# A linear-attention scan: projections between the state products in two halves, in an accumulator bank of their own

## The chip, the cores and the metric

The kernel runs on one core of one Trainium2 chip. The metric is the device time of one execution in microseconds (us), the median of three runs. Five engines work side by side, each through its own list of instructions in order: TensorE (PE in the rows, its weight loads PEld), VectorE (DVE), ScalarE (ACT), GpSimd (POOL) and SyncE (SP), which issues the DMAs here. TensorE writes its products into eight accumulator banks of 128 x 512 numbers; a bank can be written again when its reader, VectorE or ScalarE, is done.

## The reference

A transformer block with gated linear attention and a short convolution, then 16 experts, then a second block. The change touches the first block's mixer alone:

```python
q, zf_f, zf_b, i, g, gate_b, gate_c, v = split_proj(h @ w_in_l)
o_hg, s_f, s_b = hgrn2_mix(q, i, zf_f, zf_b, g, lb_f, lb_b, s0_f, s0_b, hg_gain)
u = gate_c * v
y = dwconv3(u.reshape(b, grid_rows, GRID_W, SC_WIDTH), conv_l).reshape(b, t, SC_WIDTH)
y = gate_b * y
return jnp.concatenate([o_hg, y], axis=-1) @ w_out_l, s_f, s_b
```

`hgrn2_mix` runs a scan over the 512 tokens in 16 chunks of 32, once forward and once backward, with 4 heads of 128 x 128 state each:

```python
kv = jnp.einsum('bnjhd,bnjhv->bnhdv', k_end, v)
def step(s, inp):
    dec, kv_n = inp
    return dec[..., None] * s + kv_n, s
s_final, s_prev = lax.scan(step, s0, (decay, kv))
o_inter = jnp.einsum('bnihd,nbhdv->bnihv', q_dec, s_prev)
```

## The kernel before

The kernel is written engine by engine: `tensor`, `scalar`, `vector`, `gpsimd` and `sync` each list their instructions in order, and semaphores join them. `up(ins, name, key)` signals the end of an instruction, `wait_ge` waits for it. The order is written out by hand; no scheduler moves anything.

A projection (`project`) multiplies 1024 input features in 8 steps `k` into one bank. Each step is three products of 128 x 512 (`three`, L602 to L604: high part by high part, low by high, high by low), so a projection has 24. The weights have been divided into the two parts ahead of it, by ScalarE (`a_divide`, L380) and VectorE (`v_divide`, L386), in quarters; `weights(c, k, nk)` waits for the quarter.

`gla(d)` is one scan, `gla(0)` forward (the first), `gla(1)` backward (the second). In it `scan_products(2 * i)` (L807) computes the `kv` of two chunks into two banks, the eighth time of one chunk. VectorE updates the state with each (L2125, `("state", d, n)`), which frees that bank. `from_states(q)` (L821) multiplies four states with the queries and adds to banks 0 to 3; it waits for state 4q + 2. Between the pairs stand projections that the convolution needs: the four of gate c (`conv("c", j)`) in the first scan, the four of gate b in the second. Those of v stand between the scans.

`take` gives the next bank in turn, here of 4, 5, 6 and 7, and waits for that bank's last reader. `claim` asks for a certain bank. Both note who will read it next.

What VectorE does in a scan is a list of its own, which the projections' readers are part of:

```python
if d:
    v_divide(v, GATEB)
    convolved(0)
for i in range(16):
    ...
    if d == 0 and i in (4, 6, 8, 10):
        v_divide(v, VC_, [i // 2 - 2])
    if d and i in (1, 5, 9, 13):
        ...
        up(v.tensor_tensor(ymix[:, j, :], bank("cv", "b", j)[:, :], ymix[:, j, :], ALU.mult), "v_fill", "yb", j)
    if d and i in (1, 3, 6):
        convolved({1: 1, 3: 2, 6: 3}[i])
    if d and i in (5, 7, 9, 11):
        v_divide(v, WO, [(i - 5) // 2])
```

The state update of chunk `i` (up to 14) stands at the first "...", the wait for projection b `j = i // 4` at the second. So in the second scan the product with gate b (L2135) stands right behind states 1, 5, 9 and 13. `convolved` is two instructions (L2089, L2092). In the first scan ScalarE copies each projection of gate c out of its bank, and the gates of the second scan (`gates(1)` of ScalarE) stand behind the fourth copy. SyncE's loads of x for the output and of the first expert weights wait for the last `from_states` of the second scan, `("pe_inter", 1, 3)`.

Of the kernel before, what the change touches and what calls it, by code (L numbers as in the profile page):

```python
# [44 lines left out]
def build_program(nc, I, out):  # L45
    ctx = ExitStack()
    with ctx:
# [6 lines left out]
        def up(ins, name, *key):  # L54
            ins.then_inc(s[name], 1)
            count[name] = at[(name, *key)] = at[name] = count.get(name, 0) + 1
# [18 lines left out]
        banks = [ctx.enter_context(nc.psum_tensor(f"bank{i}", [P, 512], F32)) for i in range(8)]  # L75
# [59 lines left out]
        UH, UL = v3(memR(4096, M + 14336), 8), v3(memR(4096, XT_AT), 8)  # L135
# [16 lines left out]
        u, ymix = v3(mem(2048, M + 18432), 4), gA  # L152
# [178 lines left out]
        ZF, VI, ZB, QC, GC, GATEC, VC_, GATEB, WO = range(9)  # L331
# [227 lines left out]
        def tensor(pe):  # L559
            turn = {"order": list(range(8)), "i": 0}  # L560
# [14 lines left out]
            def claim(b, key, *reader):  # L575

                after(b)
                free[b], bank_of[key] = reader, b
                return banks[b]
# [33 lines left out]
                    ins = pe.transpose(o[:, m * n:m * n + m] if k == P else o[:, k * n:k * n + k], b, ident[0:k, 0:k])  # L613
                return ins

            def project(o, c, j, xh, xl, nk=8, m=128):

                wh, wl = tiles(c, nk)
                z = slice(128 * j, 128 * j + m)
                for k in range(nk):  # L620
                    weights(c, k, nk)
                    ins = three(o, wh[:, k, z], wl[:, k, z], xh[:, k, :], xl[:, k, :], k == 0, k == nk - 1)
                return ins
# [13 lines left out]
            o = take(("pt",), "v_pre", "pt")  # L637
# [70 lines left out]
            for k in range(8):  # L708
# [9 lines left out]
                for j in range(4):  # L718
                    z = slice(128 * j, 128 * j + 128)
                    ins = three(os_[j][:, :], wh[:, k, z], wl[:, k, z], UH[:, k, :], UL[:, k, :], k == 0, k == 7)  # L720
            up(ins, "pe_proj", "zf")
            turn["order"], turn["i"] = [0, 1, 2, 3], 0
            for t in range(2):
                pe.wait_ge(s["v_pre"], val("v_pre", "cn", t))
                for half in range(2):
                    o = take(("cf", t, half), "a_proj", "cf", t, half)
# [3 lines left out]
            o = take(("pt2",), "v_pre", "pt2")  # L730
            up(turn_blocks(o, [stage[:, i, :] for i in range(1, 5)]), "pe_pre", "pt2")
            turn["order"], turn["i"] = [4, 5, 6, 7], 0
            for t in range(4):
                o = take(("vtok", t), "a_proj", "vtok", t)
# [3 lines left out]
            for t in range(2):  # L738
                o = take(("vctx", t), "a_proj", "vctx", t)
# [3 lines left out]
            for h in range(4):  # L743
                o = take(("sigb", h), "a_proj", "sigb", h)
                up(project(o[:, :], ZB, h, UH, UL), "pe_proj", "sigb", h)
            ctx_state(1)
            for h in range(4):
                o = take(("q", h), "a_proj", "q", h)
                up(project(o[:, :], QC, h, UH, UL), "pe_proj", "q", h)
            for t in range(4):  # L750
                o = take(("gtok", t), "a_proj", "gtok", t)
# [10 lines left out]
                up(ins, "pe_ada", "rest")  # L762

            def conv(which, j):
                c = {"c": GATEC, "v": VC_, "b": GATEB}[which]
                reader = {"c": ("a_fill", "c", j), "v": ("v_fill", "u", j), "b": ("v_fill", "yb", j)}[which]
                o = take(("cv", which, j), *reader)
                up(project(o[:, :], c, j, UH, UL), "pe_fill", which, j)

            def gla(d):  # L770
                K = gK[d]
                pe.wait_ge(s["v_gla"], val("v_gla", "gates", d))
                for t in range(4):
                    o = take(("kt", d, t), "a_gla" if t % 2 else "v_gla", "kt", d, t)
                    up(turn_blocks(o, [K[:, h, 128 * t:128 * t + 128] for h in range(4)]), "pe_gla", "kt", d, t)

                def scored(t):
                    o = take(("sc", d, t), "v_gla", "sc", d, t)
                    z = slice(128 * t, 128 * t + 128)
                    for h in range(4):  # L780
                        ins = pe.matmul(o[:, 128 * h:128 * h + 128], gE[:, h, z], gD[:, h, z], start=True, stop=True)
                    up(ins, "pe_scores", d, t)

                scored(0)
                for t in range(4):
                    if t < 3:
                        scored(t + 1)
                    if d == 0:
                        after(t)
                        free[t] = ("v_mix" if t % 2 else "a_mix", "osb", t)  # L790
                    pe.wait_ge(s["v_gla"], val("v_gla", "sc", d, t))
                    for h in range(4):
                        ins = pe.matmul(banks[t][:, 128 * h:128 * h + 128], scT[t % 2][:, 128 * h:128 * h + 128],
                                        vtok[:, t, 128 * h:128 * h + 128], start=d == 0 and h == 0, stop=False,
                                        skip_group_check=True)
                    up(ins, "pe_gla", "o", d, t)
                def scan_products(i):

                    os_ = [(n_, take(("kv", d, n_), "state", d, n_)) for n_ in (i, i + 1) if n_ < 15]
                    if i == 0:  # L800
                        pe.wait_ge(s["v_gla"], val("v_gla", "kt", d, 2))
                        pe.wait_ge(s["a_gla"], val("a_gla", "kt", d, 3))
                    for h in range(4):
                        for n_, o in os_:
                            t, c = divmod(15 - n_ if d else n_, 4)
                            pp = slice(32 * c, 32 * c + 32)
                            ins = pe.matmul(o[:, 128 * h:128 * h + 128], gB[pp, t, 128 * h:128 * h + 128],  # L807
                                            vtok[pp, t, 128 * h:128 * h + 128], start=True, stop=True)
                    up(ins, "pe_scan", d, i)

                def from_states(q):

                    pe.wait_ge(s["state"], val("state", d, 4 * q + 2))
                    if q == 0:
                        pe.wait_ge(s["v_proj"], val("v_proj", "s0", d))
                    for h in range(4):
                        for i in range(4 * q, 4 * q + 4):
                            n = 15 - i if d else i
                            t, c = divmod(n, 4)
                            prev = Sring[:, (i - 1) % 7, h, :] if i else S0[:, d, h, :]  # L820
                            ins = pe.matmul(banks[t][32 * c:32 * c + 32, 128 * h:128 * h + 128],  # L821
                                            gD[:, h, 32 * n:32 * n + 32], prev, start=False, stop=False,
                                            skip_group_check=True)
                    up(ins, "pe_inter", d, q)

                for i in range(8):
                    scan_products(2 * i)
                    if i % 2 == 0:
                        conv("b" if d else "c", i // 2)
                    if i in (2, 4, 6, 7):  # L830
                        from_states((i - 1) // 2)

            ada_rest()
            gla(0)
# [30 lines left out]
            for t in range(4):  # L865
                o = take(("mix", t), "v_mix", "ml", t)
                pe.wait_ge(s["v_mix"], val("v_mix", "on", t))
                up(turn_blocks(o, [osb[:, t, 128 * h:128 * h + 128] for h in range(4)]), "pe_mix", "o", t)
            for t in range(4):
                pe.wait_ge(s[f"x{t // 2}"], 32)  # L870
                for half in range(2):
                    o = take(("xr", t, half), "a_mix", "xr", t, half)
# [5 lines left out]
            o = take(("brow",), "v_route", "brow")  # L878
            pe.wait_ge(s["small"], 64)
            pe.wait_ge(s["adaT"], val("adaT", "rest"))  # L880
            for k in range(8):
                ins = pe.matmul(o[:, 0:16], adaT[:, 24 + k, 0:1].to_broadcast([P, P]), WR[:, k, :], start=k == 0, stop=k == 7)
# [1943 lines left out]
```

## Time and profile before

| | us |
|---|---|
| median of three runs | 2161.07 (2160.69 to 2161.09) |
| profiled execution: span from the first to the last instruction | 2159.6 |
| its own time, with what lies around the span (as the median has it) | about 2161.1 |
| first scan, 213.2 to 252.1 | 38.9 |
| projections of v, 252.1 to 275.1 | 23.0 |
| second scan, 285.0 to 323.9 | 38.9 |

Times in the rows count from the span's start. A row of an engine in order of time has the start, the length, the engine, the line of the code, the operation and its tiles, how many records of that kind stand in a row (for TensorE a weight load and its product are two), and in brackets how long the engine stood idle before it and who ended that. Products overlap: the distance of two starts is what one costs, not its length. TensorE's clock is given as the share that was granted, over a stretch.

### The profile page before, as it was taken

To read this page: it belongs to the slowest core of one execution; us is meant where nothing else is said; L and a number is where in the kernel's file an instruction comes from. 1 tells how busy PE (TensorE), PEld (TensorE's weight loads), DVE (VectorE), ACT (ScalarE), POOL (GpSimd) and SP (SyncE) were. 2 spreads that over 40 slices of the span, in tenths; PEclk is the share of its full clock that TensorE was granted. 3 is DMA by queue.
4 is the path that set the end of the run, shared out by engine and by line. 5 is a ranking of instruction groups with operands and counts; after the bars stand their busy time and mean duration, and the time that the engine had idled before them with its cause. 6 is when DMAs were issued, how large, how long until landed. Compare 5 with 4: busy or idle time off the path is not lost.

```text
span 2159.6 us, 23580 instructions
## 1 busy us (share of the span) xinstructions
PE 2011.6 (93%) x9832; PEld 1255.7 (58%) x9832; DVE 921.3 (43%) x1484; ACT 568.8 (26%) x879; POOL 60.5 (3%) x107
## 2 busy tenths in 40 slices
PE   7999999899889899898989988998999999999998
PEld 5888777443333334242424324775588888888886
DVE  4665674320101111111101003777787656666555
ACT  5433313100000000000000002337535444334445
POOL 1000010000000000000000000004300000000000
PEclk9999999899999999999999999999999999999999
DMA  9462116699999999999999997141123232323231
GB/s 341 161 229 79 40 60 252 254 387 418 428 428 427 429 428 427 428 428 428 427 427 428 427 428 306 61 117 40 40 84 112 88 117 78 117 78 108 79 115 50
DMA packets 107802, 529.05 MB, mean 245 GB/s; under 512 B 15037, under 2 KB 43825, under 8 KB 82865
## 3 DMA queue, kind: packets, MB, share of 16 engines
q1 hardware_dynamic: 107697, 527.55, 61.2%
q8 instruction: 79, 1.29, 0.2%
q14 instruction: 26, 0.21, 0.0%
HBM read 525.43 MB, written 2.10 MB: 244 GB/s over the span
## 4 chain that ended last, share of the span: by engine, by line
PE 84%; DMA 6%; DVE 5%; issue 3%; ACT 2%; POOL 1%; SPq 0%; POOLq 0%; ACTq 0%; DVEq 0%
PE bank L999 22%; PE bank L602 14%; PE bank L603 14%; PE bank L604 14%; PE bank L1050 6%; DMA f<-in_w_gate_dram 5%; PE bank L960 3%; PE bank L973 3%; PE bank L613 2%; DMA f<-in_w_in_dram 1%; PE bank L1247 1%; PE bank L1138 1%; ACT high L1692 1%; PE bank L807 1%; DVE high L2302 1%
## 5 line engine op out<-in xcount | busy, mean ns | idle before, releaser
L999 PE MATMUL bank<-f,high 128*64 128x512 f32 x2048 | 469.3, 604 | 48.6 <-issue 31.6
L602 PE MATMUL bank<-r 128*128 128x512 f32 (+1 forms) x1016 | 403.4, 397 | 13.7 <-DVE high L2125 4.7
L603 PE MATMUL bank<-r 128*128 128x512 f32 (+1 forms) x1016 | 398.8, 393 | 0.0
L604 PE MATMUL bank<-r 128*128 128x512 f32 (+1 forms) x1016 | 398.3, 392 | 0.0
L999 PEld LDWEIGHTS bank<-f,high 128*64 128x64 f32 x2048 | 153.0, 138 | 335.1 <-issue 320.3
L2277 DVE SCALAR_TENSOR_TENSOR f<-bank,low,f 128x512 f32<-128x512 f32 x64 | 48.0, 750 | 505.7 <-PE bank L973 505.7
L1050 PE MATMUL bank<-f,high 128*64 128x512 f32 x1024 | 230.4, 608 | 18.8 <-issue 18.8
L1400 ACT ACTIVATE high<-bank 128x512 f32<-128x512 f32 (+2 forms) x93 | 51.4, 583 | 677.7 <-PE bank L613 335.8
L602 PEld LDWEIGHTS bank<-r 128*128 128x128 f32 (+1 forms) x1016 | 191.0, 188 | 65.8 <-issue 9.8
L603 PEld LDWEIGHTS bank<-r 128*128 128x128 f32 (+1 forms) x1016 | 191.2, 188 | 42.1 <-issue 1.7
L604 PEld LDWEIGHTS bank<-r 128*128 128x128 f32 (+1 forms) x1016 | 190.8, 188 | 41.8
L386 DVE TENSOR_TENSOR r<-f,r 128x1024 fp32r<-128x1024 f32 (+3 forms) x172 | 194.8, 1185 | 31.8 <-ACT r L380 31.7
L1050 PEld LDWEIGHTS bank<-f,high 128*64 128x64 f32 x1024 | 79.1, 140 | 164.4 <-issue 164.2
L380 ACT ACTIVATE r<-f 128x1024 fp32r<-128x1024 f32 (+3 forms) x172 | 164.0, 1018 | 27.7 <-DMA f<-in_w_in_dram 12.4
L602 PE MATMUL bank<-r,r 128*128 128x512 f32 (+1 forms) x400 | 149.9, 375 | 0.0
L604 PE MATMUL bank<-r,r 128*128 128x512 f32 (+1 forms) x400 | 149.2, 373 | 0.0
L603 PE MATMUL bank<-r,r 128*128 128x512 f32 (+1 forms) x400 | 149.1, 373 | 0.0
L2265 DVE TENSOR_SCALAR high<-bank,low 128x128 f32<-128x128 f32 x64 | 25.5, 408 | 218.0 <-PE bank L960 218.0
L1625 ACT ACTIVATE high<-bank 128x512 f32<-128x512 f32 x32 | 16.5, 602 | 308.6 <-PE bank L999 308.6
L2364 DVE SCALAR_TENSOR_TENSOR f<-high,low,f 128x511 f32<-128x511 f32 (+14 forms) x120 | 88.5, 738 | 3.0
L602 PEld LDWEIGHTS bank<-r,r 128*128 128x128 f32 x400 | 75.4, 188 | 16.1 <-issue 2.0
L604 PEld LDWEIGHTS bank<-r,r 128*128 128x128 f32 x400 | 75.4, 188 | 13.4
(360 smaller groups left out, 1734.4 us busy)
## 6 DMA issues: line engine op xcount, KB each, us to landing
f<-in_w_up_dram SPq DMA_DIRECT2D x64, 2048.0 KB, 21.7
f<-in_w_down_dram SPq DMA_DIRECT2D x64, 2048.0 KB, 21.4
f<-in_w_gate_dram SPq DMA_DIRECT2D x63, 2048.0 KB, 21.5
f<-in_w_in_dram SPq DMA_DIRECT2D x13, 2048.0 KB, 7.9
f<-in_w_up_dram SPq DMA_DIRECT2D x22, 1024.0 KB, 6.9
high<-in_w_ada_dram SPq DMA_DIRECT2D x32, 512.0 KB, 5.3
f<-in_w_ada_dram SPq DMA_DIRECT2D x4, 2048.0 KB, 15.3
f<-in_w_out_dram SPq DMA_DIRECT2D x4, 2048.0 KB, 7.8
```

The costliest lines, as they stand in the source:

```text
L380: up(a.activation(high_part(c)[:, z], whole(c)[:, z], ACT.Copy), "hi", c, i)
L386: up(v.tensor_tensor(low_part(c)[:, z], whole(c)[:, z], high_part(c)[:, z].bitcast(F32), ALU.subtract), "lo_v", c, i)
L602: pe.matmul(o, wh, xh, start=first, stop=False)
L603: pe.matmul(o, wl, xh, start=False, stop=False)
L604: return pe.matmul(o, wh, xl, start=False, stop=last)
L960: ins = pe.matmul(o, H2[:, t, 128 * k:128 * k + 128], Sp[i][:, t, :], start=t == 0, stop=t == 3)
L973: up(pe.matmul(o[:, :], ys[:, 128 * d:128 * d + 128], SgT[p % 2], start=True, stop=True), "pe_comb", p, d)
L999: ins = pe.matmul(o[64 * e:64 * e + 64, :], xsT[p % 2][:, 2 * k + r, 64 * e:64 * e + 64], ws[e](2048 * r + 512 * fc), start=k == 0 and r = ...
L1050: ins = pe.matmul(o[f][64 * e:64 * e + 64, :], hT[:, 4 * k + r, 64 * e:64 * e + 64], ws[e](1024 * r + 512 * f), start=k + r == 0, stop=k = ...
L1400: return a.activation(o, i, ACT.Copy)
L2277: up(v.scalar_tensor_tensor(out=XT[:, d, :], in0=bank("cb", p, d)[:, :], scalar=adaT[:, 40 + d, 0:1], in1=XT[:, d, :], op0=ALU.mult, op1=A ...
L2364: ins = v.scalar_tensor_tensor(out=CO[:, j, s_:], in0=CI[:, j, :T - s_], scalar=cw2[:, k:k + 1], in1=CO[:, j, s_:], op0=ALU.mult, op1=ALU.add)
```

## The change

The four projections of each scan are cut into two halves of four steps, 12 products each, and one half stands behind every pair of state products, where a whole one stood behind every second pair. They have bank 6 to themselves: the state products take banks 4, 5 and 7 in turn, and the turn begins anew at both ends of a scan. The signal that a projection is done (`pe_fill`) is sent behind its second half.

```diff
-            def project(o, c, j, xh, xl, nk=8, m=128):
+            def project(o, c, j, xh, xl, nk=8, m=128, ks=None):
...
-                for k in range(nk):
+                for k in ks or range(nk):
...
+            def conv_half(which, j, half):
+                c, reader = (GATEB, ("v_fill", "yb", j)) if which == "b" else (GATEC, ("a_fill", "c", j))
+                if half == 0:
+                    claim(6, ("cv", which, j), *reader)
+                ins = project(banks[6][:, :], c, j, UH, UL, ks=range(4 * half, 4 * half + 4))
+                if half:
+                    up(ins, "pe_fill", which, j)
...
+                turn["order"], turn["i"] = [4, 5, 7], 0
                 for i in range(8):
                     scan_products(2 * i)
-                    if i % 2 == 0:
-                        conv("b" if d else "c", i // 2)
+                    conv_half("b" if d else "c", i // 2, i % 2)
                     if i in (2, 4, 6, 7):
                         from_states((i - 1) // 2)
+                turn["order"], turn["i"] = [4, 5, 6, 7], 0
```

On TensorE, the start of the second scan before the change, up to the first `from_states` (L807 is a product of a pair, shown where it waits; L602 the first product of a projection or of a quarter of its weights; L821 the first of `from_states`):

```order
L807 MATMUL bank4<-high,f_26880_2048 128x128 [waits s_v_gla,s_a_gla]
...
L602 MATMUL bank6<-r_39168_4096,r_12288_4096 128x512 [waits s_lo_v,s_v_gla]
...
L807 MATMUL bank7<-high,f_26880_2048 128x128 [waits s_state,s_v_gla]
...
L807 MATMUL bank5<-high,f_26880_2048 128x128 [waits s_v_fill,s_state]
...
L602 MATMUL bank7<-r_39168_4096,r_12288_4096 128x512 [waits s_state]
...
L821 MATMUL bank3<-high,f_28928_2048 32x128 [waits s_v_proj,s_state]
```

The same place of the changed kernel (L814 is the pair's product there, L828 that of `from_states`):

```order
L814 MATMUL bank4<-high,f_26880_2048 128x128 [waits s_v_gla,s_a_gla]
...
L602 MATMUL bank6<-r_39168_4096,r_12288_4096 128x512 [waits s_lo_v,s_v_gla]
...
L814 MATMUL bank7<-high,f_26880_2048 128x128 [waits s_state,s_v_gla]
...
L602 MATMUL bank6<-r_39168_4096,r_12288_4096 128x512 [waits s_lo_v]
...
L814 MATMUL bank5<-high,f_26880_2048 128x128 [waits s_state]
...
L602 MATMUL bank6<-r_39168_4096,r_12288_4096 128x512 [waits s_v_fill]
...
L828 MATMUL bank3<-high,f_28928_2048 32x128 [waits s_v_proj,s_state]
```

Before, the whole first projection stood ahead of the second pair, and the second projection waited for a state, whose bank it took over. Now half of the first projection stands behind the second pair; the third pair (bank 5 and bank 4) waits for states 1 and 2, and the second projection for the reader of the first (s_v_fill).

On VectorE, the same stretch before the change, from state 0 to state 2 (each update is four instructions, one for each head):

```order
L2125 SCALAR_TENSOR_TENSOR high<-high,low,bank4 128x128 [waits s_pe_scan,s_pe_inter]
L2125 SCALAR_TENSOR_TENSOR high<-high,low,bank4 128x128 x3
L2125 SCALAR_TENSOR_TENSOR high<-high,low,bank5 128x128 [waits s_pe_scan,s_pe_inter,s_state]
L2125 SCALAR_TENSOR_TENSOR high<-high,low,bank5 128x128 x3
L2135 TENSOR_TENSOR f_24832_2048<-bank6,f_24832_2048 128x512 [waits s_v_fill,s_pe_fill]
L2089 SCALAR_TENSOR_TENSOR f_24832_2048<-high,low,f_24832_2048 128x8x63 [waits s_a_fill,s_v_fill]
L2092 SCALAR_TENSOR_TENSOR f_24832_2048<-high,low,f_24832_2048 128x8x63 [waits s_v_fill]
L2125 SCALAR_TENSOR_TENSOR high<-high,low,bank7 128x128 [waits s_pe_scan,s_pe_inter,s_state]
```

And of the changed kernel:

```order
L2133 SCALAR_TENSOR_TENSOR high<-high,low,bank5 128x128 [waits s_pe_scan,s_pe_inter,s_state]
L2133 SCALAR_TENSOR_TENSOR high<-high,low,bank5 128x128 x3
L2143 TENSOR_TENSOR f_24832_2048<-bank6,f_24832_2048 128x512 [waits s_v_fill,s_pe_fill]
L2097 SCALAR_TENSOR_TENSOR f_24832_2048<-high,low,f_24832_2048 128x8x63 [waits s_a_fill,s_v_fill]
L2100 SCALAR_TENSOR_TENSOR f_24832_2048<-high,low,f_24832_2048 128x8x63 [waits s_v_fill]
L2133 SCALAR_TENSOR_TENSOR high<-high,low,bank7 128x128 [waits s_pe_scan,s_pe_inter,s_state]
```

Nothing has moved on VectorE but the line numbers, by 8: the product that reads a projection (s_pe_fill) still stands ahead of state 2.

## Rows read from the trace of the kernel before

**Rows 1.** the page: span, busy time of the engines, the last chain by engine

```profile
span 2159.6 us, 23580 instructions
...
PE 2011.6 (93%) x9832; PEld 1255.7 (58%) x9832; DVE 921.3 (43%) x1484; ACT 568.8 (26%) x879; POOL 60.5 (3%) x107
...
PE 84%; DMA 6%; DVE 5%; issue 3%; ACT 2%; POOL 1%; SPq 0%; POOLq 0%; ACTq 0%; DVEq 0%
```

**Rows 2.** busy time by stage; behind the last comma clock, DMA share, GB/s

```profile
213.20:252.10 38.90, 35.65 (x346) 28.39 (x345) 21.03 (x64) 9.24 (x12) 0.00 (x0) 0.98 0.11 38
...
285.00:323.90 38.90, 34.85 (x346) 27.86 (x345) 32.51 (x79) 6.31 (x8) 5.61 (x4) 1.00 0.09 29
...
407.30:1380.00 972.70, 884.45 (x4015) 357.64 (x4016) 148.34 (x229) 67.91 (x116) 0.00 (x0) 0.98 0.95 402
```

**Rows 3.** TensorE in order of time, second scan: start, length, engine, line, idle before

```profile
284.99 1.16 PE L807 MATMUL bank<-high,f 32*128 32x128 f32 x16
286.08 0.50 PE L602 MATMUL bank<-r 128*128 128x512 f32 x1
...
291.83 2.10 PE L807 MATMUL bank<-high,f 32*128 32x128 f32 x32
295.14 0.50 PE L602 MATMUL bank<-r 128*128 128x512 f32 x1 [1.21 <-DVE high L2125]
...
304.40 0.50 PE L602 MATMUL bank<-r 128*128 128x512 f32 x1 [0.76 <-DVE high L2125]
...
320.40 1.15 PE L807 MATMUL bank<-high,f 32*128 32x128 f32 x8
322.87 1.08 PE L821 MATMUL bank<-high,f 128*32 128x128 f32 x32 [1.31 <-DVE high L2125]
```

**Rows 4.** VectorE in order of time, the second scan

```profile
289.70 2.28 DVE L2125 SCALAR_TENSOR_TENSOR high<-high,low,bank 128x128 f32<-128x128 f32 x8
291.93 0.69 DVE L2135 TENSOR_TENSOR f<-bank,f 128x512 f32<-128x512 f32 x1
292.54 0.73 DVE L2089 SCALAR_TENSOR_TENSOR f<-high,low,f 128x504 f32<-128x504 f32 x1
293.31 0.74 DVE L2092 SCALAR_TENSOR_TENSOR f<-high,low,f 128x504 f32<-128x504 f32 x1
...
301.01 0.69 DVE L2135 TENSOR_TENSOR f<-bank,f 128x512 f32<-128x512 f32 x1 [1.14 <-PE bank L604]
301.62 1.22 DVE L386 TENSOR_TENSOR r<-f,r 128x1024 fp32r<-128x1024 f32 x1
```

**Rows 5.** TensorE in order of time, the first scan

```profile
222.53 0.50 PE L602 MATMUL bank<-r 128*128 128x512 f32 x1 [0.45 <-DVE high L2125]
...
229.29 1.72 PE L807 MATMUL bank<-high,f 32*128 32x128 f32 x32
231.74 0.50 PE L602 MATMUL bank<-r 128*128 128x512 f32 x1 [0.73 <-DVE high L2125]
...
250.22 1.92 PE L821 MATMUL bank<-high,f 128*32 128x128 f32 x32 [1.31 <-DVE high L2125]
```

**Rows 6.** TensorE around the last product of each scan, with its clock

```profile
246.80:250.20 3.40, 2.11 (x41) 1.00 0.68 195
250.20:253.90 3.70, 3.68 (x37) 0.54 1.00 382
...
322.80:326.50 3.70, 3.63 (x43) 1.00 1.05 402
```

**Rows 7.** ScalarE, then VectorE, between the scans

```profile
249.01 1.28 ACT L1503 ACT_TABLE_LOAD   x1 [1.56 <-PE bank L807]
...
266.26 2.29 DVE L2045 TENSOR_TENSOR high<-f,low 128x2048 f32<-128x2048 f32 x1
...
275.31 0.69 DVE L2083 TENSOR_TENSOR high<-bank,high 128x512 f32<-128x512 f32 x1 [4.86 <-PE bank L604]
```

**Rows 8.** what the DMA queue waited for, 300 to 340 us

```profile
SPq L476 <- PE bank L821: 1.7, 1, 1.7
```

More of the change, by code:

```diff
@@ L764, in conv @@
             def conv(which, j):
-                c = {"c": GATEC, "v": VC_, "b": GATEB}[which]
-                reader = {"c": ("a_fill", "c", j), "v": ("v_fill", "u", j), "b": ("v_fill", "yb", j)}[which]
+                c, reader = VC_, ("v_fill", "u", j)
                 o = take(("cv", which, j), *reader)
                 up(project(o[:, :], c, j, UH, UL), "pe_fill", which, j)
+            def conv_half(which, j, half):
[5 more added lines that the diff above has]
+                    up(ins, "pe_fill", which, j)
             def gla(d):
```

## The prediction

> **What bounds the kernel now.** I read the page first, then the busy time by stage, then each engine in order of time through the two scans. On the page TensorE is busy 93% of a span of 2159.6 us and holds 84% of the chain that ended last [rows 1]. So the question for each edit is what it does to TensorE's order, and what TensorE waits for there. The changed code covers two stretches of equal length: the first scan, 213.2 to 252.1, and the second, 285.0 to 323.9, each 38.9 us [rows 2]. Vector work differs: 21.0 us in the first, 32.5 us in the second [rows 2]. That is the number to keep in mind. In the first scan VectorE has 18 us to spare, in the second 6.
>
> In both scans TensorE waits four times for a state update (L2125). In the second it waits 1.21, 0.76, the like once more and 1.31 us [rows 3], 38.9 - 34.85 = 4.0 in all [rows 2]; in the first 0.45, 0.73, the like once more and 1.31 [rows 5], 38.9 - 35.65 = 3.25 in all [rows 2]. These 7.3 us are all that the change can win from waits. The last one stands before `from_states(3)`: TensorE issues the single product of state 14 (L807, 1.15 us), and can then only wait for that state.
>
> **Durations.** In the second scan, from start to start [rows 3]: one lone pair of state products takes 286.08 - 284.99 = 1.09; two pairs back to back 2.10, or 1.72 behind `from_states` [rows 5]; the lone last product 1.15; a projection from 286.08 to 291.83, 5.75; `from_states` 1.08, some 1.0 with its overlap. Check: 4 x 5.75 + (1.09 + 2.10 + 1.72 + 1.72 + 1.15) + 4 x 1.0 + 4.0 waiting = 38.8, against 38.9. On VectorE [rows 4]: a state update (291.93 - 289.70) / 2 = 1.12; the product with gate b (L2135) 0.61 from start to start; a `convolved` (L2089 and L2092) 1.43; a quarter of a division (L386) 1.22, less overlap 1.15.
>
> **First scan.** Nothing is added or removed, only cut. A half projection has no row. From below it is 5.75 / 2 = 2.88; from above a changed shape costs what separates a lone pair from one in a run, 1.09 - 0.86 = 0.23, so 3.11. I take 2.97, near the middle. TensorE's work is then 8 x 2.97 + 7 x 1.09 + 1.15 + 4 x 1.0 = 36.5, against 38.9 - 4.0 = 34.9 now: the cuts cost 1.6, 0.9 of it in the three runs of two pairs that are broken up (with 2.88 and 3.11 for a half: 0.9 and 2.7). Do waits stay? Each pair wants the state three before it (three banks instead of four). Between two pairs there are at least 2.97 us of projection, and two updates with one division take 2 x 1.12 + 1.15 = 3.4, inside the 4.06 of one step. The last state is covered by the last half: 1.12 against 2.97. No wait is left, and the scan takes 36.5 instead of 38.9: 2.4 less. Bank 6 is read by a ScalarE copy that ends well within the pair that follows, so its wait costs nothing.
>
> The clock adds to this. The last wait of the first scan is followed by a stretch of 3.7 us with a granted clock of 0.54, which is the 1.2 GHz level of the two [rows 6]; `from_states` takes 1.92 there against 1.08 in the second scan, where the clock stayed at 1.00 [rows 3, 5, 6]. Such a stretch costs 3.7 x 0.46 = 1.7 us, about half of it behind the scan. Ahead of it TensorE had been busy 2.11 of 3.40 us, with small products [rows 6]. Without that wait I expect it not to fall: another 0.85 less. First scan and what follows: 3.25 less. Bounds: 4 less, with the cheap cuts, and 0.4 less, with the dear ones and a clock that falls all the same.
>
> Does the gain pass through? TensorE goes on with `conv("v", j)`, and at 275.31 it is VectorE that waits for it, 4.86 us, long after its gates ended at 268.5 (266.26 + 2.29) [rows 7]. ScalarE will begin the gates behind its copy of the fourth projection, at 213.2 + 36.5 - 1.0 + 0.7 = 249.4, against 249.01 now [rows 7], so they come 0.4 late. The slack of 4.86 covers 0.4 + 3.25, and the whole 3.25 arrive at the second scan.
>
> **Second scan.** Here VectorE's own order, which the change leaves as it is, matters. Behind state 1 stands the product that reads projection b 0, then `convolved(1)`, then state 2 [rows 4]. Now projection b 0 is whole before the second pair, so VectorE goes straight on. With halves it is whole only behind the second pair, and state 2 is queued behind it. And TensorE's third pair (states 4 and 5) needs the bank of state 2. Projections 1, 2 and 3 repeat this at states 6, 10 and 14. So a wait of VectorE for TensorE is followed by one of TensorE for VectorE. In us from the first pair's start:
>
> State 0 comes at 4.71 + 1.12 = 5.83 (289.70 - 284.99 = 4.71, set by VectorE's GATEB division, not by the products), and the second pair, at TensorE by 4.06, needs its bank: wait 1.8. Pair to 6.94, half to 9.91. Then 0.1 to be seen, 0.61 + 1.43 + 1.12 on VectorE: 13.16, wait 3.25. Pair, half, `from_states`, pair, half: 22.3. Then 0.1 + 0.61 + 1.15 + 1.12: wait 3.0, to 25.3. The same round again to 34.4, wait 3.0, to 37.4. Pair, half, `from_states`, last product, half: 46.6. Then 0.1 + 0.61 + 1.12: wait 1.85, and `from_states(3)` ends at 49.4. Waits: 12.9 instead of 4.0. The scan takes 49.4 instead of 38.9, 10.5 more (bounds 9 and 12, by the prices of the cuts).
>
> **Behind it** nothing absorbs this. The output projection needs the last product with gate b, which at 47.3 is done before the scan ends. The queue's loads of x and of the first expert weights stand behind a wait for `from_states(3)` (L821) [rows 8], so they start as much later.
>
> **The clock in the second scan.** Five waits of 1.8 to 3.25 us stand there, each longer than the 1.31 behind which the clock once fell and once did not [rows 3, 5, 6]. From none to five stretches of 1.7 us are possible; of eight waits of now one brought a fall. I take one, since projections of near 3 us stand between. By the Trainium skill (TensorE: Matmul & The Clock Gate, A second HAM failure mode: psum-queue depth-cycling), short pauses between groups of products while the accumulator banks are cycled make the clock fall and rise again and again; the trace agrees in one of the two scans, with the 0.54. That would rather be the full 8.5 us than one stretch; it is the first rival.
>
> **Sum.** -3.25 + 10.5 + 1.7 = +8.95. The profiled execution has a span of 2159.6 us; the median of the runs, 2161.07, is 1.5 above it, for what lies around the span. 2159.6 + 8.95 + 1.5 = 2170.05; I say 2170.
>
> **Rivals.**
> 1. The clock falls at each of the five waits of the second scan: -3.25 + 10.5 + 8.5 = +15.75, so 2177. For it: the waits are longer than the one that brought a fall. Against it: the three waits before the last one in each scan brought none, and each new one is followed by some 3 us of dense work. Chance 0.12.
> 2. The delay is absorbed. Between 407 and 1380 us the DMA engines are busy 0.95 of the time at 402 GB/s [rows 2], so the experts' weights may set that stage's end and TensorE's late start cost nothing: 2161 or slightly under. Against it: their stream itself starts behind `from_states(3)` [rows 8]. It decides only if the queue gets its first weights before the scan's end, and it can't. Chance 0.05.
> 3. Faster: the second scan gains as the first does, 2.4 us each and the 0.85 of the clock, 2161.07 - 5.65 = 2155.4. This needs VectorE to reach state 2 before TensorE asks, that is the product with gate b must find its projection at once: it would have to be whole at 291.93, as now, or VectorE would need 3 us of slack at each of four places, against 6.4 us in the whole scan that lie at its waits. For it speaks only that the waits of now are met by this cut. Chance 0.03.
> 4. The change does nothing that can be measured, since gain and loss cancel: the loss would have to be some 3 instead of 10.5, with one of the four rounds held up and not all. Chance 0.05.
>
> **Chances and range.** Forecast 0.75 (its own range 2166 to 2174: none to two falls of the clock, bounds of the cuts). A measurement of this kernel tells about 0.2%, 4.3 us, from no change. Slower by more: 0.75 + 0.12 = 0.87. Within it: 0.05 + 0.05 = 0.10. Faster: 0.03. For 8 in 10 I leave out rivals 2 to 4 and half of rival 1: 2166 to 2176.
>
> **What the next profile would show.** First scan about 36.5 us, in which TensorE waits for no state update; no low clock at its end. Second scan about 49 us; before the pairs for states 4, 8 and 12 a wait of TensorE for a state update of some 3 us; on VectorE, a wait for TensorE before each product with gate b. I am wrong if VectorE doesn't wait there, if TensorE's pairs don't ask for the state behind it, or if the clock stays low for long.

## The result, and where the time went

The changed kernel takes 2174.64 us (median of 4 runs, 2171.36 to 2177.21), the kernel before 2160.88 (4 runs on the same chip). The ratio is 1.0066, with a 95% interval of 1.0055 to 1.0078: slower, by 13.8 us. The forecast was 9 us: the direction and the range of 2166 to 2176 held, but the time lies just above the 2166 to 2174 that the forecast gave itself for none to two falls of the clock. The profiled execution took 2172.74 us, its span 2171.0, 11.4 more than the span before.

The busy time by stage answers to [rows 2]. The columns behind each stretch are its length, busy time of TensorE, of its weight loads, of VectorE, ScalarE and GpSimd, then clock, DMA share, GB/s. The stretches are the first scan, the projections of v, the products ahead of the second scan, the second scan, and the experts:

```profile
212.50:249.10 36.60, 36.60 (x346) 28.42 (x345) 21.03 (x64) 6.50 (x9) 0.00 (x0) 1.00 0.01 1
249.10:271.30 22.20, 22.20 (x100) 18.03 (x97) 14.88 (x14) 14.23 (x15) 0.00 (x0) 1.00 0.27 96
271.30:281.20 9.90, 9.49 (x81) 9.01 (x79) 6.89 (x11) 2.41 (x4) 0.00 (x0) 1.00 0.58 213
281.20:337.00 55.80, 42.71 (x346) 32.94 (x346) 32.32 (x79) 6.33 (x9) 5.59 (x4) 0.88 0.03 10
...
420.30:1392.00 971.70, 886.12 (x4014) 358.60 (x4015) 148.67 (x229) 67.39 (x115) 0.00 (x0) 0.98 0.95 402
```

The first scan takes 36.6 us instead of 38.9, and TensorE is busy in all of it. The second takes 55.8 instead of 38.9, with TensorE busy for 42.7 and a mean clock of 0.88. Its first product starts 3.76 us earlier than before (281.23 against 284.99), and of these 0.75 were there before the first scan began (212.48 against 213.23 before), so 3.0 are the change's. It ends 12.9 us later.

TensorE in order of time through the second scan (start, length, engine, line, idle time before and its releaser), as in [rows 3]. L814 is a pair of state products, L602 the first product of a half, L828 `from_states`:

```profile
281.23 1.16 PE L814 MATMUL bank<-high,f 32*128 32x128 f32 x16
282.32 0.50 PE L602 MATMUL bank<-r 128*128 128x512 f32 x1
...
287.21 1.16 PE L814 MATMUL bank<-high,f 32*128 32x128 f32 x16 [1.86 <-DVE high L2133]
288.30 0.50 PE L602 MATMUL bank<-r 128*128 128x512 f32 x1
294.69 2.08 PE L814 MATMUL bank<-high,f 32*128 32x128 f32 x16 [3.34 <-DVE high L2133]
296.70 0.80 PE L602 MATMUL bank<-r 128*128 128x512 f32 x1
...
301.30 1.08 PE L828 MATMUL bank<-high,f 128*32 128x128 f32 x32
...
309.50 1.16 PE L814 MATMUL bank<-high,f 32*128 32x128 f32 x16 [3.04 <-DVE high L2133]
...
315.09 1.08 PE L828 MATMUL bank<-high,f 128*32 128x128 f32 x32
...
323.27 1.28 PE L814 MATMUL bank<-high,f 32*128 32x128 f32 x16 [3.04 <-DVE high L2133]
...
328.88 1.08 PE L828 MATMUL bank<-high,f 128*32 128x128 f32 x32
...
335.83 1.08 PE L828 MATMUL bank<-high,f 128*32 128x128 f32 x32 [1.81 <-DVE high L2133]
```

Five waits for a state update stand there: 1.86, 3.34, 3.04, 3.04 and 1.81, 13.1 us in all. VectorE shows the other side. Where [rows 4] had the product with gate b right behind state 1, it now waits for the projection each time (L2143; the two that are not shown are 5.13 and 6.44 us):

```profile
285.94 2.28 DVE L2133 SCALAR_TENSOR_TENSOR high<-high,low,bank 128x128 f32<-128x128 f32 x8
291.39 0.69 DVE L2143 TENSOR_TENSOR f<-bank,f 128x512 f32<-128x512 f32 x1 [3.17 <-PE bank L604]
291.99 0.73 DVE L2097 SCALAR_TENSOR_TENSOR f<-high,low,f 128x504 f32<-128x504 f32 x1
292.76 0.74 DVE L2100 SCALAR_TENSOR_TENSOR f<-high,low,f 128x504 f32<-128x504 f32 x1
293.42 2.28 DVE L2133 SCALAR_TENSOR_TENSOR high<-high,low,bank 128x128 f32<-128x128 f32 x8
...
306.49 0.69 DVE L2143 TENSOR_TENSOR f<-bank,f 128x512 f32<-128x512 f32 x1 [7.17 <-PE bank L604]
```

State 2 begins at 293.42, and 1.3 us later, at 294.69, TensorE goes on. The two engines take turns.

The rest is the clock. Granted clock behind the second, third and fourth wait, from the pair's start to `from_states` (length, TensorE busy, clock):

```profile
294.60:301.30 6.70, 6.61 (x28) 0.58 0.01 2
309.40:315.10 5.70, 5.60 (x30) 0.70 0.02 4
323.20:328.90 5.70, 5.63 (x32) 0.70 0.01 3
```

In each a stretch at the low level (1.2 GHz) is averaged with one at the high. From pair to `from_states` it is 6.61, 5.59 and 5.61 us, where the forecast's 1.09 + 2.97 are 4.06 (in the first scan a pair and a half take 4.07, from 216.56 to 220.63): 2.55, 1.53 and 1.55 lost, 5.6 in all. From its first product to the next stage's the second scan takes 55.6 us (281.23 to 336.84): 50.0 of work and waits, and 5.6 of low clock.

Behind the scan the delay holds: the experts' first large product starts at 423.6 instead of 410.9, their last at 1308.7 instead of 1296.2. 1.9 us come back at 1530 to 1560, in a stage of the second block, where the kernel before had a clock of 0.93 over 24 us and this one 1.00. These two rows are of the kernel before and the changed one:

```profile
1528.00:1552.00 24.00, 21.34 (x137) 0.93 0.10 30
```

```profile
1540.50:1564.50 24.00, 21.61 (x145) 1.00 0.18 62
```

### The profile page after: what moved, and what is told of

Same layout as the page of the kernel before. It is cut to its first block, busy times and chain, and to the rows that moved or that the text cites. A ratio compares the mean times of both kernels' runs of the same rounds, so it can differ in the third digit from the quotient of the medians.

```text
span 2171.0 us, 23580 instructions
## 1 busy us (share of the span) xinstructions
PE 2018.4 (93%) x9832; PEld 1259.3 (58%) x9832; DVE 921.3 (42%) x1484; ACT 568.6 (26%) x879; POOL 60.0 (3%) x107
## 4 chain that ended last, share of the span: by engine, by line
PE 83%; DMA 6%; DVE 6%; issue 3%; ACT 2%; SPq 0%; ACTq 0%; DVEq 0%
PE bank L1007 21%; PE bank L602 14%; PE bank L603 14%; PE bank L604 14%; PE bank L1058 6%; DMA f<-in_w_gate_dram 5%; PE bank L968 3%; PE bank L981 3%; PE bank L613 2%; PE bank L814 1%; DMA f<-in_w_in_dram 1%; DVE r L386 1%; PE bank L1146 1%; ACT high L1700 1%; DVE high L2310 1%
## 5 line engine op out<-in xcount | busy, mean ns | idle before, releaser
L602 PE MATMUL bank<-r 128*128 128x512 f32 (+1 forms) x1016 | 406.0, 400 | 9.1 <-DVE r L1953 2.7
L602 PEld LDWEIGHTS bank<-r 128*128 128x128 f32 (+1 forms) x1016 | 192.0, 189 | 61.2 <-issue 10.1
L602 PE MATMUL bank<-r,r 128*128 128x512 f32 (+1 forms) x400 | 150.0, 375 | 0.5 <-DVE r L2491 0.5
L602 PEld LDWEIGHTS bank<-r,r 128*128 128x128 f32 x400 | 75.4, 188 | 16.8 <-issue 2.9
```

The source lines that it names most:

```text
L602: pe.matmul(o, wh, xh, start=first, stop=False)
```

## The experiments

Theory: VectorE reaches state 2 only behind its product with gate b, whose projection now ends later; TensorE waits for that state, and these waits bring the clock down. Rivals: cutting or the three banks are dear in themselves; the clock falls for reasons of its own. The first four kernels shared 21 runs of the kernel before (median 2160.24), the last four 15 others (2160.56).

### One scan at a time

The halves and the own bank only where `d` is 0, and in the second kernel only where it is 1:

```diff
...
+                halves = d == 0
-                turn["order"], turn["i"] = [4, 5, 7], 0
+                turn["order"], turn["i"] = [4, 5, 7] if halves else [4, 5, 6, 7], 0
...
+                    if halves:
+                        conv_half("b" if d else "c", i // 2, i % 2)
+                    elif i % 2 == 0:
+                        conv("b" if d else "c", i // 2)
```

> Halves and a bank of their own in the first scan alone; the second scan stays as before the change. My theory (the first scan gains by the waits that go, the second loses because VectorE reaches state 2 only behind a projection that now ends later): first scan 36.6 us instead of 38.9 with no low clock at its end, second scan 38.9 us as before, 2161 - 3.8 = 2157.3 us (2156 to 2159). Rival A (cutting a projection and rotating three banks is dear in itself, in either scan): no gain, 2161 us or more. Rival B (the clock falls somewhere else instead, by chance): 2158 to 2161 us.

> Halves in the second scan alone. My theory: all of the loss is here. The first scan stays at 38.9 us, the second takes 49.4 us plus about 2.1 us for each stretch of low clock behind a wait, three such in the profile of the changed kernel: 2161 + 10.5 to 17 = 2171.5 to 2178 us, and the changed kernel's time plus 3.8. Rival A (cutting is dear in itself, alike in both scans): half of the changed kernel's loss, about 2168 us. Rival B (the second scan is late because it starts in another phase of the clock, after a shorter first scan): the second scan goes back towards 49 us with no stretch of low clock, 2171.5 us.

Measured: the first scan alone 2156.75 us, ratio 0.9980 (0.9971 to 0.9989), 3.5 us faster. The second alone 2177.82 us, ratio 1.0086 (1.0069 to 1.0102), 17.6 us slower. The two stages of the first kernel, first scan and second scan:

```profile
213.10:249.70 36.60, 36.60 (x345) 1.00 0.01 1
281.80:320.70 38.90, 34.86 (x346) 1.00 0.09 28
```

The two effects add up, -3.5 + 17.6 = 14.1, near the 13.8 of the whole change. The whole loss lies in the second scan, and cutting alone costs no more than the waits it removes: rival A falls. In the second kernel the second scan takes 57.4 us, with the same waits (1.84, 3.34, 3.04, 3.04, 1.81), so an earlier start isn't what brings the clock down either. It fell once more than in the changed kernel: the half between the 1.84 and the 3.34 us wait was already slow (length, TensorE busy, clock, DMA share, GB/s):

```profile
291.20:296.90 5.70, 5.69 (x28) 0.70 0.01 3
```

### VectorE's product behind two more states

```diff
-                    if d and i in (1, 5, 9, 13):
+                    if d and i in (3, 7, 11, 14):
                         j = i // 4
```

> The changed kernel, but VectorE's product with gate b stands behind states 3, 7, 11 and 14 instead of 1, 5, 9 and 13. Nothing is moved on TensorE. My theory (VectorE's order makes the waits, and the waits make the clock fall): TensorE waits 1.8 us before the second pair as now, and otherwise under 0.5 us at any place; the second scan takes 39.0 us instead of 55.8, no stretch of low clock, and the kernel 2161 - 3.8 + 0.1 = 2157.4 us (2156 to 2160). Rival A (the three banks of the state products make TensorE wait for states anyway): waits of 2 us and more stay before the third, fifth and seventh pair, second scan over 44 us, 2163 us or more. Rival B (VectorE has too little slack in this scan, 6 us, and the waits go elsewhere, above all before the next first half, which waits for the product): 42 to 45 us, 2160 to 2163 us.

Measured: 2157.09 us, ratio 0.9989 (0.9977 to 1.0001), some 17 us under the changed kernel (each against its own runs of before) by a line of VectorE alone. Against the kernel before, the interval holds 1, so a gain is not shown. TensorE in the second scan, with both waits that are left:

```profile
284.56 1.16 PE L814 MATMUL bank<-high,f 32*128 32x128 f32 x16
290.55 1.16 PE L814 MATMUL bank<-high,f 32*128 32x128 f32 x16 [1.85 <-DVE high L2133]
294.61 1.16 PE L814 MATMUL bank<-high,f 32*128 32x128 f32 x16
...
305.38 0.50 PE L602 MATMUL bank<-r 128*128 128x512 f32 x1 [0.33 <-DVE f L2143]
...
322.55 1.08 PE L828 MATMUL bank<-high,f 128*32 128x128 f32 x32
```

The scan takes 39.1 us (284.5 to 323.6) with the clock at 1.00. The three long waits are gone, and so are the low stretches. Three banks for the state products make nobody wait here; both rivals of this run fall.

### Dense work in the waits

12 more products of 128 x 512 ahead of three pairs, into a bank that the pair overwrites:

```diff
-                    os_ = [(n_, take(("kv", d, n_), "state", d, n_)) for n_ in (i, i + 1) if n_ < 15]
+                    os_ = [(i, take(("kv", d, i), "state", d, i))]
+                    if d and i in (4, 8, 12):
+                        wh, _ = tiles(GATEB, 8)
+                        for k in range(12):
+                            pe.matmul(os_[0][1][:, :], wh[:, k % 8, 0:128], UH[:, k % 8, :], start=True, stop=True)
+                    if i + 1 < 15:
+                        os_.append((i + 1, take(("kv", d, i + 1), "state", d, i + 1)))
```

> The changed kernel with work added: before the third, fifth and seventh pair of the second scan TensorE does 12 more products of 128 x 512 (2.8 us each time) into a bank that the pair then overwrites. They fill the waits of 3.0 to 3.3 us and nothing uses them; the result is the same. My theory (of the 16.9 us that the second scan lost some 6.3 are low clock brought by the waits, the rest the waits): the clock stays at 1.00 through the scan, its length is 49.4 us instead of 55.8, and the kernel, with 36 products more, takes 2171 - 6.3 to 2165 to 2167 us. Rival (the low clock has another cause than an idle TensorE, such as the small products or the power drawn by others): the clock falls all the same and the time is that of the changed kernel, 2171 to 2177 us, or longer by a part of the 8.3 us of added products.

Measured: 2167.0 us (ratio 1.0038, 1.0023 to 1.0052), 7.6 us under the changed kernel by the medians (6 by the ratios) with 36 products more. The profiled execution was its slowest, 2173.56: its first scan started 2.7 us later than the changed kernel's (215.17 against 212.48), and it lost some 3.4 us more behind the start of the experts, far from the edit. One round of the scan, and then the whole scan's busy time and clock:

```profile
293.87 2.92 PE L810 MATMUL bank<-r 128*128 128x512 f32 x12
297.28 1.16 PE L820 MATMUL bank<-high,f 32*128 32x128 f32 x16 [0.48 <-DVE high L2139]
301.35 1.08 PE L834 MATMUL bank<-high,f 128*32 128x128 f32 x32
```

```profile
283.90:333.70 49.80, 45.25 (x382) 1.00 0.04 10
```

VectorE ends the waits at the same time as before, with 0.48 and twice 0.20 us left. But the clock stays at 1.00, and the scan takes 49.8 us: near the 49.4 of the prediction without any low clock. The small products are still there, so they alone don't bring the clock down; the idle time is what went. So some 6 of the 16.9 us that this scan lost are clock, brought by waits that were left empty. The last wait, 1.81 us before the last `from_states`, was not filled, and right behind the scan a low stretch of eight products follows, some 1.6 us (the distance of two starts is 0.43 there instead of 0.23):

```profile
332.60:337.90 5.30, 5.27 (x44) 0.68 1.04 394
```

The changed kernel had the same wait of 1.81 there and no low stretch. Nothing is gained by this version against the kernel before; it measures.

### Halves and banks apart

Whole projections in bank 6, three banks for the state products:

```diff
-                    conv_half("b" if d else "c", i // 2, i % 2)
+                    if i % 2 == 0:
+                        conv_half("b" if d else "c", i // 2, 0)
+                        conv_half("b" if d else "c", i // 2, 1)
```

> A bank of their own for the projections and three for the state products, but projections whole, behind every second pair, as before the change. My theory: three banks make the third, fifth and seventh pair wait for a state of the pair just before them; the first scan takes 38.9 + 3 x 0.9 = 41.6 us, the second some 42 us, the kernel 2161 + 5.8 = 2167 us, and it is the cutting, which puts 3 us between two pairs, that takes the price of three banks away. Rival (the bank of their own is what removed the waits of the first scan): 2157 to 2159 us.

Measured: 2171.39 us, ratio 1.0050 (1.0037 to 1.0064), 4 us over my number. The two scans:

```profile
213.90:255.50 41.60, 36.11 (x346) 1.00 0.09 28
287.50:340.00 52.50, 46.11 (x347) 0.79 0.08 27
```

The first is the 41.6 us that I expected; three waits of 1.4 us stand there, and the clock stays at 1.00. In the second the waits are 2.25, 1.42, 1.41 and 1.31, near what I expected too, but the clock falls behind each, and from the late pair to `from_states` TensorE takes 9.9 us three times where the first scan took 6.85 (223.27 to 230.12). That is 9 us of low clock behind waits of 2.25, 1.42 and 1.41 us, and the two short ones are as long as the waits that did nothing in the first scan. So three banks cost time where two pairs of state products stand together, and the halves take that price away.

Halves, but four banks in turn:

```diff
-                    claim(6, ("cv", which, j), *reader)
-                ins = project(banks[6][:, :], c, j, UH, UL, ks=range(4 * half, 4 * half + 4))
+                    take(("cv", which, j), *reader)
+                ins = project(banks[bank_of["cv", which, j]][:, :], c, j, UH, UL, ks=range(4 * half, 4 * half + 4))
...
-                turn["order"], turn["i"] = [4, 5, 7], 0
+                turn["order"], turn["i"] = [4, 5, 6, 7], 0
```

> The changed kernel with the halves, but four banks in turn as before the change: a projection keeps its bank over its two halves. My theory: in the first scan each of three pairs follows at once behind the second half whose bank it needs, and waits 0.7 us for ScalarE's copy, so it takes 38.7 us instead of 36.6; in the second a pair waits only for the product and the next half for the state, so 1.1 us less is lost in each of three rounds: 46.1 us plus 0 to 6 us of low clock; the kernel 2161 - 1.6 + 7.2 = 2167 us, up to 2173 us. Rival (the loss of the second scan is by the own bank, not by the halves): second scan 37 to 39 us, 2158 to 2161 us.

Measured: 2169.32 us, ratio 1.0047 (1.0033 to 1.0061). One pair in the first scan and one round of the second:

```profile
223.16 1.16 PE L814 MATMUL bank<-high,f 32*128 32x128 f32 x16 [0.78 <-ACT high L1408]
...
296.41 1.16 PE L814 MATMUL bank<-high,f 32*128 32x128 f32 x16 [0.87 <-DVE f L2143]
298.79 0.80 PE L602 MATMUL bank<-r 128*128 128x512 f32 x1 [1.21 <-DVE high L2133]
```

The first scan takes 39.2 us, with 0.78 us three times for ScalarE's copy. That is what the bank of their own buys: the 2.3 us that the first scan gained need it, as they need the halves. The second takes 51.6 us. Without the own bank the loss is still there, so it isn't the bank's.

### The moved product without the halves

The edit of VectorE's line alone, on the kernel before:

> The kernel before the change, with only VectorE's product with gate b moved behind states 3, 7, 11 and 14. It tells whether the move is worth something by itself, without the halves. By my theory it is not: in the four banks in turn the projection's bank is the next but two for a state product, so the third, fifth and seventh pair wait for the product, now behind two states: 2.9 us each time, second scan 38.9 + 1.8 + 2.4 + 2.4 = 45.5 us, 2161 + 6.6 = 2167.7 us, more if the clock falls. Rival (the gain of e3_product_behind_states came from the moved product itself): 2157 to 2160 us.

Measured: 2174.28 us, ratio 1.0064 (1.0051 to 1.0078), slower than I said by 6.6 us. The edit is the one shown for the moved product. TensorE now waits for the product itself:

```profile
295.43 2.08 PE L807 MATMUL bank<-high,f 32*128 32x128 f32 x16 [3.36 <-DVE f L2135]
...
311.46 2.08 PE L807 MATMUL bank<-high,f 32*128 32x128 f32 x16 [4.48 <-DVE f L2135]
```

The waits are 3.36, 4.48 and 3.17 where I had 2.9: in the second I had left out `convolved(3)`, which stands between states 6 and 7. It is two instructions on VectorE, 1.44 us in all, from the first of them to the next state update at 309.60:

```profile
308.16 0.74 DVE L2089 SCALAR_TENSOR_TENSOR f<-high,low,f 128x504 f32<-128x504 f32 x1
```

Behind each the clock fell, and the scan took 56.4 us. The same line that wins 17 us on the changed kernel loses 14 on the kernel before. The two orders have to be chosen together.

### A version that beats both

On top of the moved product, the division of gate b's weights leaves its place ahead of the second scan:

```diff
                 if d:
-                    v_divide(v, GATEB)
                     convolved(0)
...
+                    if d and i == 1:
+                        v_divide(v, GATEB, [2, 3])
...
             for j in range(1, 4):
+                if j == 3:
+                    v_divide(v, GATEB, [0, 1])
                 gated(j)
```

> As e3_product_behind_states, and the division of gate b's weights on VectorE, which set the 1.85 us wait before the second pair there, is moved: its first two quarters into VectorE's wait for the last projection of v, its last two behind state 1. By the theory that VectorE's order is the only limit of the second scan: the wait goes, the second scan takes 37.0 us instead of 39.1, and the kernel 2 us less than e3_product_behind_states, 2155 us (2153.5 to 2157), 0.27% under the kernel before. Rival (VectorE is now short of time elsewhere: the first two quarters delay its last product with v, or state 2 waits for the last two): the second scan starts 0.5 to 2 us later or waits 1 to 2 us before the third pair, and the time is that of e3_product_behind_states.

Measured: 2154.03 us (11 runs), ratio 0.9969 (0.9960 to 0.9979): 6.5 us under the kernel before and 20 under the changed one. The waits that are left in the second scan:

```profile
290.86 1.16 PE L814 MATMUL bank<-high,f 32*128 32x128 f32 x16 [0.25 <-DVE high L2132]
292.52 0.50 PE L602 MATMUL bank<-r 128*128 128x512 f32 x1 [0.51 <-DVE f L2144]
...
302.07 0.50 PE L602 MATMUL bank<-r 128*128 128x512 f32 x1 [0.33 <-DVE f L2144]
```

The wait of 1.85 us is gone and 0.76 have come in two other places, before the third pair and before the second projection: the scan takes 37.9 us, not 37.0. The rival's mechanism is there, under its price of 1 to 2 us; the scan does not start later, 68.7 us behind the start of the first in both kernels. In the medians this kernel is 3.1 us under the one with the moved product alone (each against its own runs of before, 6.5 and 3.2 us under them). The scan explains 1.2 of that; where the rest comes from is not shown. Likewise the profiles show some 4.1 of the 6.5 us under the kernel before between the first scan's start and the second's end.

## Why the prediction was right, and where it missed

**First scan.** Forecast 36.5 us with no wait and no low clock, measured 36.6, waits none, clock 1.00. The half, which had no row, costs 2.99 us (from 213.57 to 216.56); I had 2.97. From the first scan's start to the second's it is 68.75 us instead of 71.76, 3.0 less where I had 3.25. The saving passed through, since VectorE had the slack: it still waits 2.05 us for the last projection of v, of the 4.86 before [rows 7]. The first-scan kernel shows the gain alone, with 3.5 us. One part of it I took as given: that the clock falls at this scan's end in the kernel before. The kernel with VectorE's line moved in the old order has the same first scan and the same wait of 1.31 us, and its clock stayed at 1.00. There the way to the second scan takes 70.2 us (213.90 to 284.06), so without a fall the change gains 1.4 us of the 3.0.

**Second scan, waits.** Forecast 1.8, 3.25, 3.0, 3.0, 1.85, measured 1.86, 3.34, 3.04, 3.04, 1.81. The working by VectorE's order held, and two experiments show its cause: the scan falls back to 39.1 us when only the product's place on VectorE is changed, and with four banks again it still takes 51.6 us.

**Second scan, clock.** This is the term that I mis-sized: one stretch of 1.7 us, because dense work of 3 us stood between the waits. There were three, of 2.55, 1.53 and 1.55 us, together 5.6. That is one more than the two which my forecast allowed for, and short of my first rival, which had one behind each of five waits; that the time still lies in the range is by the half of that rival which I had let in. The kernel with work in the waits shows that the three are the waits' doing. I priced a fall by how often it had come behind waits of up to 1.31 us, and then applied that share to waits of 3. That was the weak step: there was no row for a wait of such length, and the bounds (none to 8.5 us) were all that I had. The Trainium skill speaks of short pauses between groups of products, with the banks cycled, that make the clock fall and rise again and again (TensorE: Matmul & The Clock Gate, A second HAM failure mode: psum-queue depth-cycling). The trace now agrees that it does so, with clocks of 0.58, 0.70 and 0.70; the pauses here are waits of 3 us, and two of the five waits, 1.86 and 1.81, brought no fall.

**Sum.** -3.25 + 10.5 + 1.7 = +8.95 was forecast. Measured from the first scan's start to the second's end it is -3.0 + 16.7 = +13.7, and the medians differ by 13.8 us; at the second scan's end the profile is 12.9 later, since 0.75 lie before the first scan, and in the span 11.4. Of the difference of 4.8 us, 3.9 are the clock's (5.6 against 1.7), 0.6 the second scan's work and waits (11.1 against 10.5), and 0.25 the first scan's. The runs of the changed kernel spread over 6 us. A number of falls that differs from run to run could do that, but it is not shown: there is a profile of one run only, and the kernel with the moved product, whose profiled scan has no fall, spreads over 9.6 us.

**Rivals.** The delay was not absorbed by the experts' weights: they start and end 12.5 us later. Gain and loss did not cancel, and the faster case was not this kernel's, though it was one line away from it.

## What to carry to other kernels

When work on one engine is cut finer or spread out, look at where the other engines read it in their own order. A reader that used to find its data ready can become a wait, and everything behind it in that engine's list is late too. Here state updates that TensorE needed at once stood behind a product whose bank TensorE asks for only one pair later. Set the two orders together: put the reader behind the urgent instructions that no longer depend on it.

Count a TensorE wait of a few microseconds at more than its length (here 13.1 us of waits cost 5.6 more), and don't judge by one profile or by the waits of the trace that did no harm.

## What the runs showed of the hardware that I had not expected

The length of a wait does not decide whether the clock falls. With whole projections and three banks, waits of 1.39, 1.38 and 1.41 us in the first scan left the clock at 1.00; 1.42 and 1.41 in the second were followed by stretches that cost 3 us each, more than behind the 3 us waits of the changed kernel. A pair behind such a wait in the first scan, and one in the second:

```profile
223.27 1.16 PE L814 MATMUL bank<-high,f 32*128 32x128 f32 x16 [1.39 <-DVE high L2135]
```

```profile
311.31 2.08 PE L814 MATMUL bank<-high,f 32*128 32x128 f32 x16 [1.42 <-DVE high L2135]
```

Nor do the instructions decide it. Three kernels have the old first scan unchanged, with the same last wait of 1.31 us. In the kernel before, the clock behind it was 0.54 [rows 6]. These two stretches stand at the same place of the kernel with halves in the second scan alone, and of the one with VectorE's line moved in the old order:

```profile
250.50:254.60 4.10, 4.05 (x39) 0.62 0.93 352
```

```profile
250.90:254.60 3.70, 3.69 (x44) 1.00 0.99 381
```

What decides it stays open. 36 dense products that nobody needs, put into waits of 3.0 to 3.3 us, kept the clock at 1.00 through the scan and made it 6 us shorter; behind the wait of 1.81 us that got none it fell.
